# Differential attention with each map transposed and multiplied alone, and the sample's value pass moved into the projection stage

## The edit

Attention's rows become 128 (a tile, a head, one map) cut into 192 pieces of at most 1024 columns, in three pairs of banks. Each map's exponentials are transposed and multiplied by v alone; v has a 129th column of ones per head, so the product also gives the sum. DVE and ACT take turns at copying transposed pieces from one bank. GpSimd scales, subtracts and squares once per tile. The sample's value gathers and products move to stage one, with two buffers; 13 are placed in the convolution products, 51 among the gate products. The sample's maximum, exponentials and final scaling move with them.

```diff
+    for r in range(128):
+        qt, h, m = r // 16, r // 2 % 8, r % 2
+        for c0 in range(0, n, 1024):
+            pieces.append((r, c0, min(1024, n - c0)))
...
-    vb = at("vb", G, [128, 16, 1024], BF16)
+    vb = at("vb", G, [128, 16, 8, 129], BF16)
...
-    vc = [at(f"vc{i}", X + 32768 + 4096 * i, [128, 2048], BF16) for i in range(4)]
+    vc = [at(f"vc{i}", W + 24576 + 4096 * i, [128, 2048], BF16) for i in range(2)]
...
+    def pool_value(j):
+        if j >= 2:
+            pool.wait_ge(*mm.at("dv", j - 2))
+        else:
+            pool.wait_ge(*ac.at("pS"))
+        pool.indirect_dma_start(out=vc[j % 2][:], out_offset=None, in_=cache_v2[:, :], ...
...
-        for i, oc in enumerate(PE_TILES):
-            pe_conv(i, oc)
+        pe_conv(0, PE_TILES[0], (0, 0, 0))
         pe.wait_ge(*vd.at("mxd"))
         pe.matmul(ps[:, 7, 0:16], onesf[0:16, :], mxd[:, 0:16], start=True, stop=True).then_inc(*mm.mark("peak"))
+        pe_conv(1, PE_TILES[1], (0, 2, 2))
+        pe_conv(2, PE_TILES[2], (3, 3, 3))
         for oc in range(8):
             n = 24 + oc // 2
             if oc == 4:
                 pe_conv_sums()
+                pe_sample(3)
             for k in range(3):
                 group(g_gc(oc, k), 128, TOK[k][1], w_tile(n, oc % 2), x_cols(uT, *TOK[k]), 16)
+                pe_sample(2)
...
+            elif oc == 3:
+                dve.wait_ge(*mm.at("peak"))
+                dve.tensor_tensor(out=sS[:], in0=sS[:], in1=ps[:, 7, 0:16]..., op=ALU.subtract).then_inc(*vd.mark("sSm"))
...
+    def pe_scores(s):
+        if s >= 3:
+            pe.wait_ge(*ac.at("exp", s - 3))
...
+    def pe_turn(k):
+        pe.wait_ge(*ac.at("exp", k))
+        for j in range(w // 128):
+            ins = pe.transpose(turn_view[:, j, :], pb[r % 4][:, c0 + j * 128:c0 + (j + 1) * 128], identb[:])
+    def pe_values(k):
+        wait_turned(pe, k)
+        for j in range(w // 128):
+            ins = pe.matmul(ps[:, 7, m * 129:(m + 1) * 129], aT[k % 3][:, j, :], vb[:, kb, h, :], ...
...
-            dve.scalar_tensor_tensor(out=pb[u % 2][0][:, c0:c1], in0=pb[u % 2][1][:, c0:c1], scalar=lt[:, u % 4, 3:4],
-                                     in1=pb[u % 2][0][:, c0:c1], op0=ALU.mult, op1=ALU.add).then_inc(*vd.mark("comb", u, k))
...
+            if 3 <= s < NP + 3 and on_dve(s - 3):
+                dst, src = turned(dve, s - 3)
+                dve.tensor_copy(out=dst, in_=src).then_inc(*vd.mark("aT", s - 3))
```

More of the change, by code:

```diff
@@ L62, in build, with attention_pieces @@
     return emit(table)[0]
[L65 to L69, removed]
+def attention_pieces():
+    rows, pieces = [], []
+    for r in range(128):
+        qt, h, m = r // 16, r // 2 % 8, r % 2
         nctx = 256 * (qt // 2 + 1)
         n = nctx + 256 * (qt // 2) + 128 * (qt % 2 + 1)
[L72 to L85, removed]
+        mine = []
+        for c0 in range(0, n, 1024):
+            mine.append(len(pieces))
+            pieces.append((r, c0, min(1024, n - c0)))
+        rows.append((qt, h, m, n, nctx, mine))
+    return rows, pieces
 def emit(table):
@@ L226, in emit @@
     oT = at("oT", U, [128, 8, NTOK], BF16)
[L227 to L236, removed]
-    vc = [at(f"vc{i}", X + 32768 + 4096 * i, [128, 2048], BF16) for i in range(4)]
+    pb = [at(f"pb{i}", U + 16416 + 4096 * i, [128, 2048], BF16) for i in range(4)]
+    aT = [at(f"aT{i}", C + 2048 * i, [128, 8, 128], BF16) for i in range(3)]
+    osb = [at(f"osb{i}", C + 6144 + 8256 * i, [128, 8, 2, 129]) for i in range(2)]
+    onb = at("onb", C + 22656, [128, 8, 128], BF16)
+    gat = [at(f"gat{i}", C + 24704 + 2048 * i, [128, 8, 128], BF16) for i in range(2)]
+    ot = [at(f"ot{i}", X + 32768 + 4096 * i, [128, 8, 128]) for i in range(2)]
+    vc = [at(f"vc{i}", W + 24576 + 4096 * i, [128, 2048], BF16) for i in range(2)]
+    vself = at("vself", X + 45152, [1, 1024], BF16)
     hT = at("hT", X, [128, 16, NTOK])
@@ L267, in emit @@
     k_in = [sig(f"k_in{i}", 16) for i in range(2)]
+    c_in = [sig(f"c_in{i}", 16) for i in range(2)]
+    vs_in = sig("vs_in", 16)
     def act_step(key, out, in_, func, **kw):
@@ L492, in pool_b @@
             pool_slab(19 + oc)
-        for n in range(27, 30):
-            pool_slab(n)
+        for j in range(64):
+            pool_value(j)
+            if j in (26, 38, 53):
+                pool_slab({26: 27, 38: 28, 53: 29}[j])
+        for j in range(32, 36):
+            pool.wait_ge(*v_out[j % 4].at(j))
+        pool.dma_start(out=vself[:], in_=o_vs).then_inc(*vs_in.mark("row"))
         for oc in range(0, 8, 2):
@@ L592, in pe_b @@
                 group(g_gc(oc, k), 128, TOK[k][1], w_tile(n, oc % 2), x_cols(uT, *TOK[k]), 16)
+                pe_sample(2)
             mm.also("slab", n)
+        pe.wait_ge(*vs_in.at("row"))
+        for half in range(2):
+            ins = pe.matmul(ps[32 * half:32 * half + 16, 7, :], pS[0:1, 2048:2064], vself[0:1, half * 512:(half + 1) * 512], start=False,
+                            stop=True)
+        ins.then_inc(*mm.mark("dvself"))
+        pe.wait_ge(*vd.at("lsum"))
+        for half in range(2):
+            ins = pe.matmul(ps[32 * half:32 * half + 16, 6, 0:1], lsum[:], onesf[:, 0:1], start=True, stop=True)
+        ins.then_inc(*mm.mark("sL"))
         pe.wait_ge(*slab_in[28 % 3].at(28))
@@ L603, in pe_b, with pe_sample, pe_conv @@
             mm.also("slab", n)
-    def pe_conv(i, oc):
+            if oc == 1:
+                pe.wait_ge(*vd.at("odn", 1))
+                for h in range(8):
+                    p0 = 32 * (h // 4)
+                    ins = pe.matmul(ps[:, 6 + h // 4, 8 + h:9 + h], odn[p0:p0 + 16, (h % 4) * 128:(h % 4 + 1) * 128],
+                                    sel[p0:p0 + 16, h:h + 1], start=True, stop=True)
+                ins.then_inc(*mm.mark("os"))
+            elif oc == 4:
+                pe.wait_ge(*vd.at("oss"))
+                pe.matmul(ps[:, 6, 16:24], onesf[:], sm8[:, 1, :], start=True, stop=True).then_inc(*mm.mark("oss"))
+    taken = [0]
+    def pe_sample(count):
+        for j in range(taken[0], min(64, taken[0] + count)):
+            pe.wait_ge(*c_in[j % 2].at(j))
+            for t in range(2):
+                for half in range(2):
+                    ins = pe.matmul(ps[32 * half:32 * half + 16, 7, :], pS[:, (2 * j + t) * 16:(2 * j + t + 1) * 16],
+                                    vc[j % 2][:, t * 1024 + half * 512:t * 1024 + (half + 1) * 512], start=(j == 0 and t == 0), stop=False)
+            ins.then_inc(*mm.mark("dv", j))
+        taken[0] = min(64, taken[0] + count)
+    def pe_conv(i, oc, sample):
         g = GCONV + 2 * i
@@ L620, in pe_conv @@
             ins.then_inc(*mm.mark("conv", i, q))
-        mm.also("g", g)
-        mm.also("g", g + 1)
+            pe_sample(sample[q])
     def pe_conv_sums():
@@ L974, in dve_b @@
             dve.tensor_tensor(out=c, in0=c, in1=var[:, 0:NTOK], op=ALU.mult).then_inc(*vd.mark("cen", oc))
-        dve.wait_ge(*ac.at("pS"))
-        dve.tensor_reduce(out=lsum[:], in_=pS[:].rearrange("p (t j) -> p j t", j=16), axis=AX.X, op=ALU.add).then_inc(*vd.mark("lsum"))
+        dve.wait_ge(*mm.at("sL"))
+        for half in range(2):
+            p0, p1 = 32 * half, 32 * half + 16
+            dve.reciprocal(out=scf[p0:p1, :], in_=ps[p0:p1, 6, 0:1]).then_inc(*vd.mark("srl", half))
+            dve.wait_ge(*vd.at("srl", half))
+            dve.tensor_tensor(out=scf[p0:p1, :], in0=scf[p0:p1, :], in1=coef[p0:p1, :], op=ALU.mult).then_inc(*vd.mark("scf", half))
+            dve.wait_ge(*vd.at("scf", half))
+            dve.tensor_scalar(out=odn[p0:p1, :], in0=ps[p0:p1, 7, :], scalar1=scf[p0:p1, :], scalar2=None, op0=ALU.mult).then_inc(
+                *vd.mark("odn", half))
         for oc in range(8):
@@ L982, in dve_b @@
                                   op=ALU.mult).then_inc(*vd.mark("ev", g))
+            if oc == 2:
+                dve.wait_ge(*mm.at("os"))
+                for half in range(2):
+                    dve.tensor_copy(out=sm8[:, 0, 4 * half:4 * half + 4], in_=ps[:, 6 + half, 8 + 4 * half:12 + 4 * half]).then_inc(
+                        *vd.mark("osc"))
+                dve.wait_ge(*vd.at("osc"))
+                dve.tensor_tensor(out=sm8[:, 1, :], in0=sm8[:, 0, :], in1=sm8[:, 0, :], op=ALU.mult).then_inc(*vd.mark("oss"))
+        dve.wait_ge(*ac.at("sr"))
+        dve.tensor_tensor(out=sm8[:, 0, :], in0=sm8[:, 0, :], in1=sm8[:, 2, :], op=ALU.mult).then_inc(*vd.mark("osn"))
     pool_b()
@@ L989, in emit, with on_dve, score_view, tile_at @@
     nc.all_engine_barrier()
-    ROWS = attention_rows()
-    LAST = 70
+    ROWS, PIECES = attention_pieces()
+    NP = len(PIECES)
+    LAST = NP + 26
     o_in = sig("o_in", 16)
-    vs_in = sig("vs_in", 16)
     gat_in = [sig(f"gat_in{i}", 16) for i in range(2)]
-    c_in = [sig(f"c_in{i}", 16) for i in range(4)]
     wf_in = [sig(f"wf_in{i}", 16) for i in range(8)]
[L1000 to L1026, removed]
+    DONE = {u: ROWS[2 * u + 1][5][-1] + 5 for u in range(64)}
```

(230 more changed lines are left out.)

165 lines of the change are left out of this document (34 added, 131 removed).

## The computation

```python
def diff_attend(q, k, v, q_pos, k_pos, lam):
    s = jnp.einsum("bqhmd,bkhmd->bhmqk", q, k) * (HEAD_DIM ** -0.5)
    s = jnp.where(k_pos[None, :] <= q_pos[:, None], s, NEG_INF)
    p = jax.nn.softmax(s, axis=-1)
    a = p[:, :, 0] - lam * p[:, :, 1]        # two maps per head
    return jnp.einsum("bhqk,bkhe->bqhe", a, v)
# o = rms_norm(o, g_subln) * (1 - lam_init); o_att = o * silu(gate_a)
# c = silu(layer_norm(dwconv31(g))) @ w_pw;  o_conv = c * silu(gate_c)
# h = h + concat(o_att, o_conv) @ w_out; then the gated embedding and norms
# 8 heads, head_dim 64 per map, value dim 128
```

## The kernel as it stood

| | us |
|---|---|
| time, median of 3 | 2237.42 (2234.47 to 2238.62) |
| the profiled execution: time | 2219.48 |
| the profiled execution: span of its slowest core | 2218.3 |
| PE, DVE, ACT, POOL busy | 1470.1, 1089.6, 631.6, 315.7 |
| first issue of a value gather (stage one has ended) | 1150.8 |
| first and last causal mask product of attention | 1183.6, 1840.0 |

### Profiler output for the unedited kernel

How to read it: one execution, slowest core, us unless ns; L and a number is a source line. 1 busy time by engine, 2 the same in 40 slices (tenths; PEclk the granted TensorE clock), 3 DMA queues, 4 the chain that set the end, 5 groups by cost and what they waited for, 6 DMA issues and landing times. The chain is left out here.

```text
span 2218.3 us, 24416 instructions; the slowest of 8 cores (2151.0 to 2218.3 us)
## 1 busy us (share of the span) xinstructions
PE 1470.1 (66%) x8400; PEld 816.5 (37%) x8415; DVE 1089.6 (49%) x1301; ACT 631.6 (28%) x1271; POOL 315.7 (14%) x266
## 2 busy tenths in 40 slices
PE   2445564736995698886664666666666665499886
PEld 0223343424882343333331222222223333265553
DVE  1322334436567779997232444455555662124444
ACT  1233121201220113442402333344444542011223
POOL 0002304131222531000111211111111101000000
PEclk9767887868997687777765555555555656699997
DMA  9555588977766752002129433332222212808013
GB/s 213 143 95 83 78 152 152 169 152 194 223 197 191 208 139 57 0 1 39 20 40 173 81 64 62 62 53 42 49 39 43 38 20 50 207 2 151 1 52 102
DMA packets 80756, 212.69 MB, mean 96 GB/s; under 512 B 19830, under 2 KB 52218, under 8 KB 66428
## 3 DMA queue, kind: packets, MB, share of 16 engines
q0 software_dynamic: 25504, 150.48, 34.3%
q1 hardware_dynamic: 55132, 60.64, 11.0%
HBM read 267.45 MB, written 23.87 MB: 131 GB/s over the span
## 5 line engine op out<-in xcount | busy, mean ns | idle before, releaser
L507 PE MATMUL ps<-uT,wb 128*128 128x382 bf16 (+5 forms) x2289 | 403.6, 343 | 159.0 <-DMA wb<-w_in_sl 47.5
L507 PEld LDWEIGHTS ps<-uT,wb 128*128 128x128 bf16 x2304 | 230.5, 105 | 332.2 <-issue 236.4
L900 DVE TENSOR_TENSOR kc<-kc,qrep 128x2048 f32<-128x2048 f32 (+1 forms) x65 | 154.9, 2383 | 250.6 <-DMA kc<-cache_k,idx 250.4
L270 ACT ACTIVATE pb<-ps,nm 128x1024 bf16<-128x1024 f32 (+3 forms) x192 | 178.6, 933 | 280.6 <-DVE nm L1242 135.5
L1100 PE MATMUL ps<-identb,pb 128*128 128x128 bf16 x608 | 80.0, 304 | 223.4 <-DVE pb L1265 222.4
L1238 DVE TENSOR_REDUCE smx<-ps 128x1 f32<-128x1024 f32 (+3 forms) x128 | 130.9, 1054 | 156.0 <-PE ps L1088 73.4
L918 DVE SCALAR_TENSOR_TENSOR acc<-gT,wdw,acc 128x1024 f32<-128x1024 bf16 x150 | 197.9, 1319 | 15.7
L1085 PE MATMUL ps<-kT,qT 64*128 64x512 bf16 (+3 forms) x384 | 167.1, 490 | 48.4 <-DMA qT<-scr_qr 34.1
L1367 PE MATMUL ps<-oT,wf 128*128 128x342 bf16 (+1 forms) x768 | 133.0, 317 | 37.2 <-DVE hT L1436 35.4
L903 DVE TENSOR_REDUCE sS<-kc 128x32 f32<-128x2048 f32 (+1 forms) x65 | 147.5, 2269 | 7.4 <-DVE kc L900 0.9
L1100 PEld LDWEIGHTS ps<-identb,pb 128*128 128x128 bf16 x608 | 57.2, 134 | 241.1 <-issue 241.1
(11 more groups left out here) (168 smaller groups left out, 1745.0 us busy)
## 6 DMA issues: line engine op xcount, KB each, us to landing
wb<-w_in_sl POOLq DMA_DIRECT2D x28, 1024.0 KB, 12.1
wf<-w_out_sl POOLq DMA_DIRECT2D x8, 1024.0 KB, 30.7
wf<-w_pg_sl POOLq DMA_DIRECT2D x8, 1024.0 KB, 12.9
xb<-xT_own SPq DMA_DIRECT2D x8, 764.0 KB, 21.6
xb<-xT_ctx SPq DMA_DIRECT2D x8, 684.0 KB, 9.0
hT<-xT_own SPq DMA_DIRECT2D x8, 684.0 KB, 27.7
o_yT<-hT SPq DMA_DIRECT2D x8, 684.0 KB, 5.5
o_kT<-zf SPq DMA_DIRECT2D x8, 512.0 KB, 10.4
```

Of the source, the lines that this page charges most:

```text
L270: act.activation(out=out, in_=in_, func=func, **kw).then_inc(*ac.mark(*key))
L507: ins = pe.matmul(ps[0:rows, bank(g), 0:n], lhs(c), rhs(c), start=(c == 0), stop=(c == kc_ - 1))
L900: dve.tensor_tensor(out=kq, in0=kv, in1=qrep[0:r, 0:1024].unsqueeze(1).to_broadcast([r, n, 1024]), op=ALU.mult).then_inc(*vd.mark("kq", j))
```

## Forecast, written ahead of the run

Attention was taken as a loop of waits with no engine full, and gathers in stage one as paced by two buffers' turn-round. Sum: 2237 - 210 (attention) + 150 (stage one) + 5 (last tile's GpSimd chain) = 2182 us, range 2110 to 2275.

## Measured

New time over old: 1.0379, so slower.

The kernel became slower: 2307.17 us median (2286.33 to 2322.39, 4 runs) against 2235.94 (2218.73 to 2238.62, 4 runs); ratio 1.0379, 95% interval 1.0316 to 1.0442.

A forecast was written before the change was run, and what follows sets the result against it.

The forecast's parts named there:

- its wait for the combine: Attention loop: PE waits most before the transposes, 128 us of 400, for the combine, which the change drops from the loop.
- the mean granted clock would land between its two levels: Attention loop: 520 us if the clock stays at half, 370 at full; a fuller PE gets one between, 450 us.
- The forecast gain was 210: Attention loop: takes 450 us where it took some 660, with the combine gone and three pieces in flight.
- The 5 us forecast for the last tile's longer GpSimd chain: Last tile: its longer GpSimd chain adds 5 us to the kernel.
- I put the stage's end 150 us later.: Stage one: with the sample's gathers moved in, it ends at 1300 us where it was 1150.
- the gate products with their gathers: Stage one: 24 gate groups with two gathers each take about 175 us, not the 70 of before.
- the wait for the sample's softmax: Stage one: the first gather must wait for the softmax, which hangs on DVE's convolution; within the 150 us, no separate size.
- not 7.3: Gate groups: a buffer turns round in about 7.3 us, so with two buffers two gathers pass per 7.3 us.
- the 5.7 us that a landing needed: Sample's gathers in stage one: each lands 5.7 us after its issue, then PE needs about 1 us.
- The forecast's rival, at 2280 us: Whole kernel: clock stays at half, attention gains only 140 us, gathers cost 180; about 2280 us; chance of slower overall 0.30.
- priced that copy like the maximum: Attention at full clock: DVE's maxima and copies bind, at 1.22 us for 1024 columns.

## Afterwards

### Why the prediction was wrong

The forecast was 2182 us (2110 to 2275), faster with a chance of 0.64; the kernel took 2307 us against 2236, ratio 1.038 (1.032 to 1.044).

**Main cause.** The sample's value pass, 64 gathers with 256 small products, was moved from a place where it was almost free to one where it sets the pace. In the old attention it cost 22 us: with gathers and products left out, that stage went from 657.5 to 635.6. Between convolution and gate products it costs about 242: with the pass left out of the new kernel, stage one, counted from the transpose of the sample's maxima to the first mask product of attention, went from 569.5 to 327.6 us (before the change it was 320.8) and the whole kernel took 2038.2 us. Of the 242, 169 come with the gathers: with 62 of the 64 gathers left out and all products kept, the stage took 400.1. The new attention gained 172 us in all, so the move cost more than the loop gave.

**What the forecast had right.** Attention would lose its wait for the combine (DVE making one map of two), and the mean granted clock would land between its two levels. PE's wait before the transposes over the whole stage was 218.3 us for DVE's combine and fell to 58 us for all engines together, the mean clock rose from 0.54 to 0.70, and attention went from 657.5 to 485.3. The forecast gain was 210, the measured one 172. The likely reason for the missing 38, not tested, is when the clock rose: on the slowest core the first tiles ran at 0.50 to 0.53 up to 1600 us, it was 0.60 to 0.67 up to 1700, and only then 0.78 to 0.93. Of the 172 us, 147 are the new loop's (635.6 to 488.2 with neither holding the pass). The 5 us forecast for the last tile's longer GpSimd chain did not show: from attention to the end it was 370.9 and is 371.4.

On the granted clock the Trainium skill, "TensorE: Matmul & The Clock Gate", section "What's actually happening", says that the default state is throttled and that activity releases it. By that rule a fuller PE should be at full clock soon. The trace agrees in the second half of attention and doesn't in the first 150 us, where PE was busy 86 to 91% at 0.50 to 0.53; what kept the clock there no run shows.

**The step that failed.** "I put the stage's end 150 us later." It came 249 later. Of the 150, 105 were the gate products with their gathers (175 us in place of 70); that left 45 for the wait for the sample's softmax. On core 5, counted from the transpose of the maxima:

| | before | after | later by |
|---|---|---|---|
| first gate product | 115 | 243 | 128 |
| second half of the gate products starts | 207 | 374 | 166 |
| last gate or sample product | 235 | 475 | 240 |
| first mask product of attention | 322 | 566 | 244 |

- The mis-sized term is what comes ahead of the gate products: 45 us forecast, 128 measured. PE stood 66.7 us for the peak (the largest of the sample's scores), which DVE gives after its third convolution tile, then 35.5 for softmax and first landing. With the gathers left out and the products kept, the first gate product was still 102 us late.
- The term for the gate products came out nearly right, 112 measured against 105, by luck: both of its halves were too low. The 175 was 232, and the 70 was 120, because PE had stood 53 us in the middle of its gate products for DVE's convolution. The pace was 8.9 us for two gathers beside a gate group (111 us for the first twelve groups, 102 for the others) and not 7.3. A landing of 7.0 us, four products of 1.0 and an issue of 0.94 add up to that; the forecast took the 5.7 us that a landing needed when the gathers were spread over attention.
- What the forecast lacked is the chain: softmax, then 64 gathers in turn, then 90 us to the stage's end. Its three parts, as medians of the eight cores in us after the transpose of the maxima:

| | first sample product | last sample product | first mask product of attention |
|---|---|---|---|
| the changed kernel | 162 | 479 | 570 |
| convolution products put ahead of the softmax | 154 | 454 | 547 |
| four buffers for the first 36 gathers | 158 | 440 | 529 |
| 62 gathers left out, products kept | 160 | 310 | 400 |

The last column stands 89 to 93 us behind the one before it in every row, as in the kernel before (229 for the last gate product, 321). A faster pace of the gathers moves the end. Moving PE's wait hardly does, since the first gather needs the softmax either way: with the convolution products put ahead of it the stage got only 22 us shorter. An earlier softmax, ahead of DVE's convolution tiles, is the fix that this chain suggests, and it was not tested.

Under the pace lies the DMA rate, which the forecast didn't look for. With four buffers for the first 36 gathers the stage was 40 us shorter (529.4), but the DMA share of the slowest core reached 0.99 at 146 GB/s and a landing took 10.7 us. At 3.6 us each, 64 gathers want 230 us of all DMA engines. By these numbers, started at 160 us they would end the stage at about 480, still 160 us later than before; this is an estimate, not measured.

Beside that rate, the Trainium skill, "DMA: Bandwidth & Descriptors", section "Where 436 GB/s comes from", gives about 358 GB/s as a core's share of the memory. The gathers and the weight slabs read f32 and write bf16, so 146 GB/s written are 292 read. The trace, with all eight cores gathering, stays 18% below the page's figure with the DMA engines full, and the measurement decides.

**The way to slower.** The forecast's rival, at 2280 us, wanted a clock that stays at half, so that attention gains only 140, and gathers that cost 180. Attention gained 172, and stage one cost 249; that its total came near is the sum of two misses. The range was built around the attention loop; the larger error sat in the stage that received the work.

### What to carry to other kernels

A long stream of transfers that rides under a stage bound by waits is almost free there. Before moving it, ask when its first transfer can start in the new place, add up its bytes at the rate that full DMA engines reach, and compare that with the time that the stage then has left: here the softmax came at 160 us and the last gate product had stood at 229, so 230 us of gathers met about 70. The whole stretch was 321 us long, so by their rate alone, an estimate, the gathers would have fitted it if they could have started with it. Take the time to landing from a stretch as crowded as the new place will be. With two buffers the pace was the turn-round, with four the DMA engines were nearly full, and putting the convolution products first gave only 22 us.

### What the runs showed of the hardware that was not expected

- Indirect gathers from f32 to bf16, with two weight slabs among them, kept the 16 DMA engines of the slowest core full (share 0.99) at 146 GB/s written; the other cores had 0.83 to 0.93 at 132 to 152. The median landing was 5.7 us with the gathers spread over attention, 7.0 with two buffers in turn, and 10.7 with four.
- DVE copied 1024 bf16 columns out of PSUM in 692 ns, while its maximum over 1024 f32 columns took 1222 ns and ScalarE's copy of 896 bf16 columns 923 ns. The forecast had priced that copy like the maximum.
- TensorE's granted clock didn't follow the busy share: 0.50 with PE busy 91% (1450 to 1500 us), 0.93 with PE busy 75% (1750 to 1800 us), in one loop whose rows grow from 384 to 2048 columns. Part of that is the clock's own effect, since the same product keeps PE busy longer at the low clock: 251 products fill 45.6 us of the first stretch, 358 fill 37.7 us of the second.
